# Attention in one kernel: a sample step behind every four prompt steps

### What is the reference?

```python
s = jnp.einsum('bqkgd,bskd->bkgqs', qblk, k) * scale      # 128 queries, 1024 or 256 keys
p = jax.nn.softmax(s, axis=-1)
o = jnp.einsum('bkgqs,bskd->bqkgd', p, v)
```

```python
mod = jnp.dot(jax.nn.silu(c), w_ada) + b_ada
sh1, sc1, g1, sh2, sc2, g2 = jnp.split(mod, 6, axis=-1)
```

### What does the change do?

Steps are numbered in groups of five: four prompt steps (one tile of queries) and then one sample step. A chunk of the modulation is made in the fourth and in the fifth step of every group, and each is summed in the same step, behind the turns. The chunk's product now has one PSUM place for both kinds of step; the sample steps used another.

```diff
-        part2_ps, part2_sb = [PS[:, 7, 128:384], PS[:, 5, 0:256]], RW[:, 2048:2304]
+        part2_ps, part2_sb = PS[:, 7, 128:384], RW[:, 2048:2304]
...
             def __init__(self, n):
-                self.n, self.tile, self.pair = n, n // 4, n % 4
+                group, place = n // 5, n % 5
+                prompt = place < 4
+                self.n = n
+                self.tile, self.pair = (group, place) if prompt else (T_PROMPT // P + group // 4, group % 4)
                 self.heads = HEADS[self.pair]
-                prompt = self.tile < T_PROMPT // P
...
-                self.chunk = (n // 4 if n % 4 == 3 else None) if prompt else n - 4 * (T_PROMPT // P) + T_PROMPT // P
+                self.chunk = 2 * group + place - 3 if place >= 3 else None
...
-                act.activation(part2_sb, part2_ps[not st.prompt], ACT.Copy).then_inc(mod_parts_copied, 1)
+                act.activation(part2_sb, part2_ps, ACT.Copy).then_inc(mod_parts_copied, 1)
...
-                partial(part2_ps[not st.prompt], w_mod[chunk % MOD_SLOTS]).then_inc(mod_parts_done, 1)
+                partial(part2_ps, w_mod[chunk % MOD_SLOTS]).then_inc(mod_parts_done, 1)
...
                 if st.chunk is not None:
                     pe.wait_ge(y_c_ready, st.n - 1)
-                    if not st.prompt and not steps[st.n - 1].prompt:
-                        mod_sum(st.chunk - 1)
                     mod_part(st)
                 turn_prob(st)
-                if st.chunk is not None and st.prompt:
+                if st.chunk is not None:
                     mod_sum(st.chunk)
                 if st.n:
                     weighted(steps[st.n - 1])
-            pe.wait_ge(y_c_ready, STEPS - 1)
-            mod_sum(MOD_CHUNKS - 1)
             weighted(steps[-1])
```

### What did one profiled run look like?

One profiled execution on the slowest core, in us unless ns is written; L12 is line 12 of the kernel. 1 busy time (PEld: TensorE's weight loads), 2 busy tenths in 40 slices (PEclk: granted clock), 3 DMA queues, 4 the chain that ended last, 5 costly groups with the idle time before them and its releaser, 6 DMA issues.

```text
span 2579.1 us, 33176 instructions
## 1 busy us (share of the span) xinstructions
PE 2518.2 (98%) x13428; PEld 1782.3 (69%) x13428; DVE 1032.5 (40%) x1895; ACT 455.6 (18%) x848; POOL 378.6 (15%) x478
## 2 busy tenths in 40 slices
PE   7999999999999999999999999989999999999997
PEld 3555666677777777777775444667888878888785
DVE  2566777422354544455456467851000000000005
ACT  2334776200111100011102112120000000000003
POOL 2334443000000000000050012021111111111113
PEclk9999999999999999999999999999999999999999
DMA  7004112210111101101011072449777787777875
GB/s 273 25 16 122 39 50 85 64 33 25 33 42 32 41 17 42 49 25 41 25 41 53 17 278 90 163 178 347 270 246 259 240 278 267 248 258 240 278 268 204
DMA packets 228991, 342.08 MB, mean 133 GB/s; under 512 B 7312, under 2 KB 108976, under 8 KB 228896
## 3 DMA queue, kind: packets, MB, share of 16 engines
q1 hardware_dynamic: 220704, 318.27, 36.1%
q0 software_dynamic: 8192, 22.49, 3.4%
HBM read 312.66 MB, written 28.08 MB: 132 GB/s over the span
## 4 chain that ended last, share of the span: by engine, by line
PE 92%; ACT 2%; POOL 2%; DVE 1%; DMA 1%; issue 1%; SPq 1%; DVEq 0%; POOLq 0%; ACTq 0%
PE PS L2180 35%; PE PS L2403 21%; PE PS L2421 9%; PE PS L2084 6%; PE PS L2279 5%; PE PS L2175 4%; PE PS L2410 2%; POOL RT L740 2%; PE PS L2126 2%; ACT RT L971 2%; PE PS L2053 1%; DMA R<-in_w_in_dram 1%; PE PS L2349 1%; PE PS L2136 1%; PE PS L2385 1%
## 5 line engine op out<-in xcount | busy, mean ns | idle before, releaser
L2403 PE MATMUL PS<-RQ,R 128*128 128x160 f32 (+1 forms) x3072 | 423.9, 298 | 0.0
L2403 PEld LDWEIGHTS PS<-RQ,R 128*128 128x128 f32 x3072 | 416.6, 190 | 0.4 <-issue 0.4
L2180 PE MATMUL PS<-R,RW 128*128 128x320 f32 x928 | 255.9, 432 | 0.0
L2180 PE MATMUL PS<-RQ,RT 128*128 128x320 f32 x912 | 250.2, 432 | 0.0
L1828 DVE TENSOR_TENSOR RQ<-RQ,PS 128x160 f32<-128x160 f32 (+1 forms) x128 | 40.8, 319 | 481.3 <-ACT RQ L1160 481.3
L2180 PEld LDWEIGHTS PS<-R,RW 128*128 128x128 f32 x928 | 175.9, 190 | 72.8 <-issue 0.2
L2421 PE MATMUL PS<-R,RQ 128*128 128x512 f32 x512 | 224.4, 596 | 0.5 <-DVE RQ L1828 0.5
L2180 PEld LDWEIGHTS PS<-RQ,RT 128*128 128x128 f32 x912 | 172.9, 190 | 71.6 <-issue 0.2
L724 POOL TENSOR_TENSOR carried<-half 128x1 f32<-128x1 f32 x154 | 52.1, 338 | 893.3 <-DVE RQ L1834 492.3
L2421 PEld LDWEIGHTS PS<-R,RQ 128*128 128x128 f32 x512 | 95.8, 190 | 121.0 <-issue 121.0
L2084 PE MATMUL PS<-R,RW 128*128 128x512 f32 (+1 forms) x480 | 176.4, 525 | 2.3 <-DMA R<-in_w_in_dram 2.3
(11 more groups left out here) (358 smaller groups left out, 3021.0 us busy)
## 6 DMA issues: line engine op xcount, KB each, us to landing
R<-in_e_w_dram SPq DMA_DIRECT2D x80, 2048.0 KB, 10.8
RV<-in_e_w_dram SPq DMA_DIRECT2D x16, 2048.0 KB, 7.9
RW<-in_w_in_dram SPq DMA_DIRECT2D x39, 512.0 KB, 4.1
R<-in_w_ada_dram SPq DMA_DIRECT2D x16, 1024.0 KB, 5.1
RT<-in_p_all_dram SPq DMA_DIRECT2D x30, 256.0 KB, 3.2
RT<-in_w_in_dram SPq DMA_DIRECT2D x13, 512.0 KB, 5.3
RY<-in_x_dram SPq DMA_DIRECT2D x10, 512.0 KB, 3.8
y_rows<-RW SPq DMA_DIRECT2D x10, 512.0 KB, 2.8
```

The costliest lines, as they stand in the source:

```text
L2180: last = pe.matmul(dst[:, h, :], a[:, k, :], b[:, k, HN * h:HN * h + HN], start=k == 0, stop=k == depth - 1)
L2403: last = pe.matmul(ab_ps[j % 2][:, m, 0:n], w_half[c][:, k, (j % 4) * P:(j % 4 + 1) * P], xgT[:, k, 0:n], start=k == 0, stop=k == KD - 1)
```

### How fast was the old version?

| what | before |
|---|---|
| median time of three runs | 2582.87 us |
| profiled execution, its own time | 2580.9 us |
| span of that execution | 2579.1 us |
| TensorE busy (matmul) | 2518.2 us, 98% |
| VectorE, ScalarE, GpSimd busy | 1032.5, 455.6, 378.6 us |
| granted TensorE clock, mean | 0.993 |
| stretch of attention (first turned probability to the first product behind it) | 231.4 to 467.9 us |
| TensorE busy in that stretch | 225.76 of 236.50 us |
| the same in the sample steps, 427.8 to 467.9 | 34.44 of 40.10 us |

### Did it help?

The kernel needs nearly the same time, 0.36% more.

The changed kernel takes 2592.86 us (median of six runs, 2591.52 to 2595.61) against 2582.94 us for the kernel before in the same runs: 1.0036 times as long, 95% interval 1.0027 to 1.0046. That is 9.9 us slower.

A forecast was written before the change was run, and what follows sets the result against it. Attention was taken as bound by a loop through TensorE and ScalarE. 6.27, seven groups of 30.45 and about 4.5 gave 223.9 us against 216.6, 7.3 more, plus about 1 for weight sums: 2591 us, between 2587 and 2594.5.

The forecast's parts named there:

- a loop through the softmax: Attention's prompt steps: scores, first turned bank, ScalarE's copies and exponentials, next scores; holds even the one behind a sample step at 6.06 us.
- the sample step: In attention, now making prompt scores: 5.8 us on TensorE, about 6.0 with the prompt exponentials, against 4.2 before.
- A group of five steps: In attention, one sample step, three prompt steps of 6.06 us and one making sample scores: 30.45 us, seven times.
- VectorE's early weight sums: In step 34 of attention, they delay a prompt step's maxima, an estimated 1 us more.
- a last sample step: At the end of attention, after the seven groups: about 4.5 us.
- The sum: Attention from 251.32 us on: step times add up to 223.9 us against 216.6 before, 7.3 more.
- the step with sample scores: Fourth step of every group in attention: takes 6.27 us with a wait for GpSimd, like the one from 427.83.
- The way to the other side: Prompt step behind a sample step falls to TensorE's own 4.7 us, 8 x 1.3 back, about 2581 us; faster 0.07.

### Why was the prediction right?

I had forecast 2591 us, slower with a chance of 0.80; 2592.86 was measured, 9.9 us or 0.36% slower.

**The main cause.** A plain prompt step (one without a chunk of the modulation) is as long as a loop through the softmax, and that loop doesn't shorten when TensorE has less to multiply. Putting a sample step between prompt steps makes seven prompt steps, one behind each sample step but the last, in which TensorE has less to do and waits 1.37 us; they take 6.06 us, as a plain prompt step does. Meanwhile the sample step itself, which now makes prompt scores, grows from 4.2 to 6.0 us, and gives back only part of that in its neighbour (6.27 instead of 7.15 for a prompt step with a chunk). A group of five steps takes 30.49 us, where four prompt steps (25.22) and a sample step (4.23) took 29.45: seven times 1.04 is 7.3 of the 10.4 us by which the stretch from the scores of step 4 on grew. The rest is VectorE's early weight sums (1.60) and a last sample step of 5.7 us instead of 4.2. Two experiments show the cause. With 16 more matmuls in each of those seven prompt steps, 6.1 us in all, the kernel took 2592.54 us, no longer than without. With the exponentials and the scalings of prompt steps halved, and TensorE's work left whole, the kernel took 2575.42 us in the changed order and 2577.12 us in the old one: the 0.36% between the orders is gone (the stretch of attention is equal within 0.4 us, an estimate that takes out 3.5 us of lower clock in the old order's trace).

The Trainium skill, Perfetto Trace Analysis, section Optimization Strategy, says that where the most-contended engine changes between regimes of a kernel, interleaving them may improve performance. Here TensorE is the busiest engine in both kinds of step (34.44 of 40.10 us even over the sample steps before), so the case is not quite the page's, and no gain came of it: interleaving made attention 12.9 us longer (247.10 against 234.20 us with the old order and the sums moved).

**The loop, point by point.** The prediction closed it through ScalarE: scores, first turned half, copies, exponentials, next scores. That loop exists, and holds the step at 5.94 us when GpSimd's scaling is halved (2586.08 us in all). But the one that set 6.06 runs through GpSimd: scaling of one head (2.85 us for 1024 columns), turn of its first half, ScalarE's copy and the exponentials of that head for the next step, their reciprocal, the next scaling. The chain of waits names it, while the wait in the timeline of TensorE names ScalarE, as its exponentials release the scores. With ScalarE's part halved alone TensorE waited 0.75 us for GpSimd instead, and the time was 2585.98 us. So the conclusion (held at 6.06) was right, and the engine named for it was the second by 0.12 us; that the wrong one did the forecast no harm is luck, as the two loops happen to be so close. The Trainium skill, GPSIMD Engine Reference, section Engine selection, compares GpSimd with VectorE and calls operations with one input roughly line-rate on GpSimd. This case's trace doesn't agree: GpSimd's scaling of 1024 columns takes 2.85 us, ScalarE's takes 1.15, and VectorE, on which no run makes this scaling, takes 2.81 us for an elementwise operation of two inputs on 2560 columns.

**The sum.** A group of five steps was put at 30.45 us and took 30.49; the step with sample scores at 6.27, and took 6.27; the sample step at 6.0, and took 6.02. The last sample step was mis-sized: 4.5 us forecast, 5.7 measured, of which 0.39 and 0.58 are waits for VectorE's copy of the output, with no other work left to cover them. VectorE's early weight sums were put at 1 us more and cost 1.60 (the sample step beside them, step 34, took 7.62 instead of 6.02, its maxima beginning behind the sums); they had cost 0.93 in the old order (4.92 instead of 3.99), which the prediction's 4.2 us for an old sample step holds already. With these terms and the group as measured the sum is 10.4 us, and the trace has 227.00 - 216.58 = 10.4.

**What the sum hid.** It counted whole steps, and so held a gain that the prediction never named. Summing each chunk behind the turn of its own step takes the sum (0.54 us of the chain of waits) out of the sample steps' loop. With that part alone, in the old order, the sample steps fell from 3.99 to 3.46 us and the kernel took 2579.33 us against 2584.53, 0.9984 of it (0.9975 to 0.9994). Taken apart in this order, the change is a small gain, 2.3 us of attention, and a larger loss, 12.9 us.

**The way to the other side.** The prediction's strongest rival was that the prompt step behind a sample step falls to TensorE's own 4.7 us, if ScalarE is early enough, for 2581 us. It stayed at 6.06. Even with both engines' softmax work halved it fell to 5.09, not to 4.7.

### What carries over to other kernels?

Before two kinds of steps are interleaved to fill idle time, write down for each step the loop that comes back to its own start (scores, turn, copies, exponentials, scaling) beside the busy engine's own work: less work for that engine shortens a step only as far as the loop lets it. Read the loop from the chain of waits and not from the one wait that the timeline prints: the two loops here differed by 0.12 us, and halving either engine's part alone took 7.5 us off, while halving both took off 18. And a change of two parts is worth splitting: one part of this one, 2.3 us of gain, was hidden under the other.

### What did the runs show of the hardware?

GpSimd's scaling by a value per partition takes 2.85 us for 1024 columns, 1.56 for 512 and 0.92 for 256, about 2.5 us for each further 1000 columns; ScalarE's takes 1.15, 0.72 and 0.51 us for the same. TensorE's plain prompt step takes 5.81 us with the softmax halved, where its records leave no more than some hundredths idle in the 6.06 us of the kernel before: a step whose records show TensorE busy throughout still had 0.25 us to give. The starts show the waits that the modelled ends cover: in the kernel before, the next product starts 1.92 us after the scores when it is a chunk's (251.32 to 253.24) and 2.03 when it is the turn, which needs GpSimd (270.48 to 272.51); with GpSimd's scaling halved the turn starts after 1.92 as well (292.02 to 293.94).
